# Five weight transfers of 128 rows, each split into one of 112 rows and two of 8 rows

## The chip, the core and the metric

The kernel runs on one NeuronCore of a Trainium2 chip. Times are microseconds (us) of the device for one execution of the whole layer. The core has a TensorE (PE), which multiplies, a VectorE (DVE), a ScalarE (ACT), a GpSimd (POOL), a SyncE (SP), which here issues nearly all transfers, and 16 DMA engines, which carry them from HBM to SBUF. SBUF has 128 partitions, and a tile of 128 rows has one row in each.

## The reference

The layer is a gated convolution and a block-sparse attention side by side, and after them a mixture of experts. Only the last part touches the change. 256 tokens choose 4 of 32 experts each, and every expert has 1024 x 2048 weights for gate and up and 1024 x 1024 for down, in float32:

```python
def moe(hn, router_w, router_b, w_gate_up, b_gate_up, w_down, b_down):
    ...
    def expert_block(args):
        xb, e = args
        gu = xb @ w_gate_up[e] + b_gate_up[e]
        gate = jnp.minimum(gu[:, :D_FF], SWIGLU_LIMIT)
        up = jnp.clip(gu[:, D_FF:], -SWIGLU_LIMIT, SWIGLU_LIMIT)
        act = (up + 1.0) * (gate * jax.nn.sigmoid(SWIGLU_ALPHA * gate))
        return act @ w_down[e] + b_down[e]
```

All 32 experts are computed, so all their weights, 403 MB, go through SBUF once.

## The kernel before, in words

The first stage, up to about 300 us, computes the mixers. The second goes through the experts in order, 0 to 31. An expert's weights come in six units of 128 rows x 4096 float32, 2 MiB each: four of gate and up (units 0 to 3) and two of down (units 4 and 5). A row of a unit is 16 KB, is contiguous in HBM, and goes to one partition of SBUF. Eleven buffers of this size (`BUFFERS`) are used in turn, and unit `i` (counted over all experts) takes place `i % 11`.

SP runs `load_expert_unit` for one unit after another. Ahead of each it waits until TensorE has finished with the unit that had this buffer eleven units before (`unit_used`). A transfer adds 16 to the semaphore `buffer_in` of its place when it has landed. TensorE waits in `wait_expert_unit` ahead of the first matmul of each unit and then runs the unit's 8 matmuls (L889 for gate and up, L949 for down; the trace shows 16 entries a unit). Between the units stand the gather of the next expert's tokens (L835), the scatter of the last one's result (L868, L870), transposes (L862, L934) and biases (L852). Unit 5 of an expert is the second half of its down product (`v == 1`): the last that TensorE reads for this expert. Only in the last expert are two of the units loaded in two parts (`LAST_IN_PARTS`).

Two other kinds of traffic use the same DMA engines in the second stage: blocks of TensorE's instructions (queue q8) and of the other engines' instructions (q14). Once, near 274 us, a small table is loaded between two units: `b_down`, 32 rows of 4 KB into 32 partitions (L529, issued at 267.5 us, behind the expert unit issued at 267.1 us and ahead of the one issued at 268.0 us).

Of the kernel before, what the change touches and what calls it, by code (L numbers as in the profile page):

```python
# [30 lines left out]
P = 128  # L31
# [80 lines left out]
EXPERT_UNITS = GU_UNITS + DOWN_UNITS  # L112
BUFFERS = 11
LAST_IN_PARTS = (GU_UNITS - 1, EXPERT_UNITS - 1)

BUFFER_ORDER = (8, 2, 3, 7, 0, 9, 1, 4, 5, 6, 10)
LATE = 4
# [41 lines left out]
def build(nc, x, table, norm_mix_g, w_in, conv_w, w_conv_out, w_attn_out, w_out, norm_ffn_g, router_w,  # L159
          router_b, w_gate_up, b_gate_up, w_down, b_down, norm_final_g, out):  # L160
    with ExitStack() as ctx:
# [3 lines left out]
        def sem(name):  # L165
            return ctx.enter_context(nc.semaphore(name))
# [141 lines left out]
        b_hi_ready = sem("b_hi_ready")  # L308
        b_lo_ready = sem("b_lo_ready")
        last_part_in = {u: sem(f"last_part_in{u}") for u in LAST_IN_PARTS}  # L310
        buffer_in = [sem(f"buffer_in{i}") for i in range(BUFFERS)]
        zeroed = sem("zeroed")
        warm_zeroed = sem("warm_zeroed")
# [72 lines left out]
        def place(it, u):  # L386

            if isinstance(it, int) and it < EXPERTS:
                i = it * EXPERT_UNITS + u
                return i % BUFFERS, i // BUFFERS + 1  # L390
            i = LAST_FIRST + u
            return i % BUFFERS, it + (i // BUFFERS + 1 - (EXPERTS - 1))

        def buffer_of(it, u):
            return buffers[BUFFER_ORDER[place(it, u)[0]]]

        def in_parts(it, u):

            return isinstance(it, int) and it == EXPERTS - 1 and u in LAST_IN_PARTS

        def wait_expert_unit(eng, it, u):

            at, loads = place(it, u)
            eng.wait_ge(buffer_in[at], loads * 16)

        def taken(tile):

            by_act = MIX_UNITS[tile][0] in BY_ACT
            count = sum((m[0] in BY_ACT) == by_act for m in MIX_UNITS[:tile + 1])
            return (taken_act if by_act else taken_dve), count  # L410
# [28 lines left out]
        def _(sp):  # L439
# [47 lines left out]
            def load_expert_unit(it, e, u):  # L487
                at = place(it, u)[0]
                if u < GU_UNITS:
                    src = w_gate_up[bass.ds(e, 1), u * 2 * P:(u + 1) * 2 * P, :].rearrange(  # L490
                        "e (p r) n -> p (e r n)", r=2)
                else:
                    v = u - GU_UNITS
                    src = w_down[bass.ds(e, 1), v * 4 * P:(v + 1) * 4 * P, :].rearrange(
                        "e (p r) n -> p (e r n)", r=4)
                if in_parts(it, u):
                    sp.dma_start(buffer_of(it, u)[:, 0:UNIT], src[:, 0:UNIT]).then_inc(last_part_in[u], 16)
                    sp.dma_start(buffer_of(it, u)[:, UNIT:], src[:, UNIT:]).then_inc(buffer_in[at], 16)
                else:
                    sp.dma_start(buffer_of(it, u)[:], src).then_inc(buffer_in[at], 16)  # L500

# [4 lines left out]
            def start(r):  # L506
# [4 lines left out]
                def load_first(i):  # L511
                    load_expert_unit(0, 0, i) if i < EXPERT_UNITS else load_expert_unit(1, 1, i - EXPERT_UNITS)
# [27 lines left out]
            def body(r, e):  # L540
                it = r * EXPERTS + e
                for u in range(EXPERT_UNITS):
                    if isinstance(it, int):
                        i = it * EXPERT_UNITS + u
                        if i < BUFFERS:
                            continue
                        if i == BUFFERS + LATE:
                            sp.wait_ge(h_moved, 1)
                            sp.wait_ge(hg_ready, 2 * TT)
                            sp.wait_ge(squared, 1 + 2 * TT)  # L550
                            load_expert_unit(*divmod(BUFFERS - 1, EXPERT_UNITS)[:1], *divmod(BUFFERS - 1, EXPERT_UNITS))
                        sp.wait_ge(unit_used, N_MIX + i - BUFFERS + 1)
                    else:
                        sp.wait_ge(unit_used, it * EXPERT_UNITS + (N_MIX + u + 1 - EXPERT_UNITS))
                    load_expert_unit(it, e, u)
# [54 lines left out]
        def _(pe):  # L610
# [267 lines left out]
            def body(r, e):  # L878
# [17 lines left out]
                for u in range(GU_UNITS):  # L896
                    if in_parts(it, u):
                        pe.wait_ge(last_part_in[u], 16)
                        for b in range(2):
                            gate_up(u, 0, b)  # L900
                    wait_expert_unit(pe, it, u)
                    if u < GU_UNITS - 1:
                        for r2 in range(2):
                            for b in range(2):
                                mm = gate_up(u, r2, b)
                    else:
                        for b in range(2):
                            for r2 in range(1 if in_parts(it, u) else 0, 2):
                                mm = gate_up(u, r2, b)
                            if b == 0:  # L910
                                mm.then_inc(gate_summed, 1)
                    mm.then_inc(unit_used, 1)
                    if u == 0 and first_expert:
                        flip_weights()
                    if u == 1:
                        if first_expert:
                            pe.wait_ge(logit_step, 2)
                        gather(g + 1, it)
                    if u == 2:
                        flip_gathered(g + 1)  # L920
# [35 lines left out]
                for v in range(DOWN_UNITS):  # L956
                    parts = in_parts(it, GU_UNITS + v)
                    if parts:
                        pe.wait_ge(last_part_in[GU_UNITS + v], 16)
                        for n in range(2):  # L960
                            for r2 in range(2):
                                down(v, r2, n)
                    wait_expert_unit(pe, it, GU_UNITS + v)
                    if v == 0:
                        for q in range(2):
                            for n in range(2):
                                for h in range(2):
                                    mm = down(v, 2 * q + h, n)
                    else:
                        for n in range(2):  # L970
                            for r2 in range(2 if parts else 0, 4):
                                mm = down(v, r2, n)
                            if n == 0:
                                mm.then_inc(y0_summed, 1)
                    mm.then_inc(unit_used, 1)
# [563 lines left out]
```

## Time and profile before

| | us |
|---|---|
| median of three runs | 1220.25 |
| the three runs | 1218.93, 1220.25, 1222.46 |
| the profiled execution | 1218.52 |
| its span, first to last instruction | 1216.3 |
| TensorE busy in the span | 1187.0 (98%) |
| weights moved, mean rate over the span | 454.09 MB, 373 GB/s |

The profiled execution took 2.2 us more than its span, and 1.7 us less than the median. TensorE is busy nearly all the time and the DMA engines are as well from about 330 us on. So neither share alone says which of the two sets the end; the views by stage and the chain of waits do.

### The profile page before, as it was taken

How to read it: one execution, taken by the hardware profiler on the slowest of the kernel's cores; microseconds unless marked ns; L12 is line 12 of the kernel's file. 1: busy time of each engine (PE TensorE's matmuls, PEld its weight loads, DVE VectorE, ACT ScalarE, POOL GpSimd, SP SyncE). 2: the span in 40 equal slices, each digit the busy share in tenths (PEclk: the TensorE clock that was granted, in tenths of full speed). 3: DMA queues.
4: the chain of work that ended last, by engine and by line, in shares of the span. 5: the costliest groups of instructions: out<-in, count | busy, mean ns of one | idle time of the engine just before them, and what ended most of it. 6: DMA issues, size and time to landing. Idle time of an engine off the chain costs nothing.

```text
span 1216.3 us, 14379 instructions
## 1 busy us (share of the span) xinstructions
PE 1187.0 (98%) x6170; PEld 593.0 (49%) x6170; DVE 328.0 (27%) x646; ACT 298.6 (25%) x488; POOL 154.8 (13%) x60
## 2 busy tenths in 40 slices
PE   9999999999999999999999999999999999999997
PEld 8988898785333333433333333334333333333333
DVE  5647932353111112111221111122111211111112
ACT  6855544433111111111111111111111111111112
POOL 4553276762000000000000000000000000000000
PEclk9999999999999999999999999999999999999999
DMA  9964445779999999999999999999999999999994
GB/s 328 299 196 148 130 149 183 248 277 385 426 427 429 427 426 429 425 428 429 427 427 425 429 429 425 428 428 427 428 429 426 429 427 427 428 427 428 429 424 198
DMA packets 65681, 454.09 MB, mean 373 GB/s; under 512 B 6577, under 2 KB 27185, under 8 KB 40785
## 3 DMA queue, kind: packets, MB, share of 16 engines
q1 hardware_dynamic: 65472, 452.89, 91.1%
q8 instruction: 50, 0.82, 0.3%
q10 hardware_dynamic: 144, 0.26, 0.1%
q14 instruction: 15, 0.11, 0.0%
HBM read 452.09 MB, written 1.05 MB: 373 GB/s over the span
## 4 chain that ended last, share of the span: by engine, by line
PE 75%; DMA 16%; DVE 4%; ACT 2%; POOL 1%; issue 1%; another core or an unknown queue 0%; SPq 0%; DVEq 0%; ACTq 0%
PE ps L889 29%; DMA buffer<-in_w_gate_up 16%; PE ps L949 15%; PE ps L707 9%; PE ps L684 7%; PE ps L835 4%; PE ps L868 2%; PE ps L870 2%; PE ps L852 2%; PE ps L934 1%; PE ps L862 1%; ACT area_a L1167 1%; POOL w_lo L579 1%; DVE w_lo L1214 1%; DVE rows L1294 0%
## 5 line engine op out<-in xcount | busy, mean ns | idle before, releaser
L889 PE MATMUL ps<-buffer,area_a 128*64 128x512 f32 x2048 | 461.0, 596 | 9.9 <-DMA buffer<-in_w_gate_up 9.2
L889 PEld LDWEIGHTS ps<-buffer,area_a 128*64 128x64 f32 x2048 | 140.3, 137 | 297.9 <-issue 273.3
L949 PE MATMUL ps<-buffer,area_a 128*64 128x512 f32 x1024 | 227.0, 595 | 4.3 <-DMA buffer<-in_w_down 0.6
L579 POOL TENSOR_TENSOR w_lo<-ring,w_hi 128x1024 fp32r<-128x1024 f32 x44 | 139.7, 3176 | 128.6 <-ACT w_hi L1011 117.5
L1458 DVE TENSOR_SCALAR area_a<-ps 128x512 f32<-128x512 f32 x32 | 22.1, 692 | 443.0 <-PE ps L889 443.0
L949 PEld LDWEIGHTS ps<-buffer,area_a 128*64 128x64 f32 x1024 | 70.3, 137 | 135.5 <-issue 126.0
L1474 DVE SCALAR_TENSOR_TENSOR y_lo<-ps,small,y_hi 128x512 fp32r<-128x512 f32 x64 | 48.1, 751 | 275.5 <-ACT y_hi L1173 245.4
L1011 ACT CAST w_hi<-ring 128x2048 fp32r<-128x2048 f32 x43 | 82.2, 1911 | 97.6 <-PE ps L707 61.8
L684 PE MATMUL ps<-a_hi,w_hi 128*128 128x256 f32 x320 | 91.8, 287 | 0.8 <-POOL w_lo L579 0.8
L1158 ACT COPY area_a<-ps 128x512 f32<-128x512 f32 x32 | 18.8, 586 | 294.8 <-PE ps L835 294.8
L684 PE MATMUL ps<-a_lo,w_hi 128*128 128x256 f32 x320 | 90.5, 283 | 0.0
L684 PE MATMUL ps<-a_hi,w_lo 128*128 128x256 f32 x320 | 90.5, 283 | 0.0
L1214 DVE TENSOR_TENSOR w_lo<-ring,w_hi 128x1024 fp32r<-128x1024 f32 x43 | 59.7, 1388 | 85.0 <-ACT w_hi L1011 84.9
L1160 ACT ACTIVATE area_a<-area_a 128x512 f32<-128x512 f32 x32 | 20.2, 631 | 198.0 <-DVE area_a L1458 198.0
L835 PE MATMUL ps<-n_tok,tab 128*64 128x512 f32 x264 | 62.3, 592 | 0.5 <-DVE tab L1419 0.5
L1173 ACT ACTIVATE y_hi<-ps,small 128x512 fp32r<-128x512 f32 x32 | 22.0, 688 | 165.9 <-PE ps L949 165.9
L684 PEld LDWEIGHTS ps<-a_hi,w_hi 128*128 128x128 f32 x320 | 61.3, 192 | 2.7 <-issue 1.7
L684 PEld LDWEIGHTS ps<-a_lo,w_hi 128*128 128x128 f32 x320 | 61.3, 192 | 0.0
L684 PEld LDWEIGHTS ps<-a_hi,w_lo 128*128 128x128 f32 x320 | 61.3, 192 | 0.0
L868 PE MATMUL ps<-y_hi,scat_sb 128*128 128x512 f32 x128 | 53.9, 421 | 0.9 <-ACT y_hi L1175 0.9
L870 PE MATMUL ps<-y_lo,scat_sb 128*128 128x512 f32 x128 | 50.6, 396 | 0.0
L707 PE MATMUL ps<-w_hi,a_hi 128*128 128x512 f32 x128 | 50.0, 391 | 0.2 <-DVE w_lo L1214 0.2
(160 smaller groups left out, 1005.9 us busy)
## 6 DMA issues: line engine op xcount, KB each, us to landing
buffer<-in_w_gate_up SPq DMA_DIRECT2D x127, 2048.0 KB, 31.9
buffer<-in_w_down SPq DMA_DIRECT2D x63, 2048.0 KB, 31.6
ring<-in_w_in SPq DMA_DIRECT2D x31, 1024.0 KB, 6.5
ring<-in_w_conv_out SPq DMA_DIRECT2D x4, 1024.0 KB, 5.0
ring<-in_w_attn_out SPq DMA_DIRECT2D x4, 1024.0 KB, 5.1
ring<-in_w_out SPq DMA_DIRECT2D x4, 1024.0 KB, 5.0
buffer<-in_w_gate_up SPq DMA_DIRECT2D x2, 1024.0 KB, 46.6
buffer<-in_w_down SPq DMA_DIRECT2D x2, 1024.0 KB, 44.1
```

What stands on the lines that cost most here:

```text
L579: pool.tensor_tensor(w_lo[n % AHEAD][:, UNIT // 2:], ring[:, n % RING, UNIT // 2:], w_hi[n % AHEAD][:, UNIT // 2:].bitcast(F32), ALU.subtr ...
L684: mm = pe.matmul(ps[:, bank, m * COLS:(m + 1) * COLS], w_parts[wp][:, k, m * P:(m + 1) * P], x_parts[xp][:, k, :], start=(k + m + wp + xp ...
L707: mm = pe.matmul(ps[:, bank, :], x_parts[xp][:, KH * half + k, t * P:(t + 1) * P], w_parts[wp][:, k, :], start=(half + k + xp + wp == 0), ...
L835: mm = pe.matmul(ps[n * SLOTS:(n + 1) * SLOTS, XG, :], onehot[:, t, :], n_tok[:, t, n * HALF:(n + 1) * HALF], start=(t == 0), stop=(t == T ...
L852: pe.matmul(ps[h * SLOTS:(h + 1) * SLOTS, GATE + b, :], pick[rows, h, :], b_gu[rows, :], start=True, stop=False, skip_group_check=True)
L868: pe.matmul(ps[:, 4 + 2 * t + n, :], scat_sb[:, t, :], y_hi[:, n, :], start=False, stop=False, skip_group_check=True)
L870: return pe.matmul(ps[:, 4 + 2 * t + n, :], scat_sb[:, t, :], y_lo[:, n, :], start=False, stop=True, skip_group_check=True)
L889: mm = pe.matmul(ps[h * SLOTS:(h + 1) * SLOTS, GATE + b, :], xg_t[:, 2 * (u % 2) + r2, (u // 2) * SLOTS:(u // 2 + 1) * SLOTS], buffer_of(i ...
L949: return pe.matmul(ps[h * SLOTS:(h + 1) * SLOTS, Y0 + n, :], act_t[:, r2, v * SLOTS:(v + 1) * SLOTS], buffer_of(it, GU_UNITS + v)[:, lo:lo ...
L1011: act.copy(w_hi[n % AHEAD][:], ring[:, n % RING, :]).then_inc(hi_done, 1)
L1214: dve.tensor_tensor(w_lo[n % AHEAD][:, 0:UNIT // 2], ring[:, n % RING, 0:UNIT // 2], w_hi[n % AHEAD][:, 0:UNIT // 2].bitcast(F32), ALU.sub ...
L1474: dve.scalar_tensor_tensor(out=y_lo[:, n, :], in0=ps[:, Y0 + n, :], scalar=w_slot[:, 0:1], in1=y_hi[:, n, :].bitcast(F32), op0=ALU.mult, o ...
```

## The change

Experts 6, 11, 16, 21 and 26 are marked. Their unit 5 is no longer one transfer of 128 rows. It is one of the rows 0 to 111 and two more of 8 rows each, rows 112 to 119 and 120 to 127. Only eight of the sixteen DMA engines carry each of those small ones. Bytes, buffers and order of the units stay as they were. TensorE waits, ahead of the first matmul on such a unit, for three semaphores instead of one.

```diff
+UNEVEN_EXPERTS = (6, 11, 16, 21, 26)
...
+        eight_in = [sem(f"eight_in{i}") for i in range(2)]
...
+        def uneven(it, u):
+
+            return isinstance(it, int) and it in UNEVEN_EXPERTS and u == EXPERT_UNITS - 1
+
         def wait_expert_unit(eng, it, u):
 
             at, loads = place(it, u)
             eng.wait_ge(buffer_in[at], loads * 16)
+            if uneven(it, u):
+                for i in range(2):
+                    eng.wait_ge(eight_in[i], 16 * (UNEVEN_EXPERTS.index(it) + 1))
...
+                elif uneven(it, u):
+                    sp.dma_start(buffer_of(it, u)[0:P - 16], src[0:P - 16]).then_inc(buffer_in[at], 16)
+                    for i in range(2):
+                        few = slice(P - 16 + 8 * i, P - 8 + 8 * i)
+                        sp.dma_start(buffer_of(it, u)[few], src[few]).then_inc(eight_in[i], 16)
                 else:
                     sp.dma_start(buffer_of(it, u)[:], src).then_inc(buffer_in[at], 16)
```

On SP's queue this is the place of expert 6 before the change: its units 3 to 5 and the first two of expert 7. A row names the line, the buffer written, the source and rows x columns.

```order
L500 DMA buffer_50<-in_w_gate_up 128x4096 [waits unit_used]
L500 DMA buffer_53<-in_w_down 128x4096 [waits unit_used]
L500 DMA buffer_54<-in_w_down 128x4096 [waits unit_used]
L500 DMA buffer_55<-in_w_gate_up 128x4096 [waits unit_used]
L500 DMA buffer_72<-in_w_gate_up 128x4096 [waits unit_used]
```

The same place of the changed kernel, where the lines stand 14 further down:

```order
L514 DMA buffer_50<-in_w_gate_up 128x4096 [waits unit_used]
L514 DMA buffer_53<-in_w_down 128x4096 [waits unit_used]
L509 DMA buffer_54<-in_w_down 112x4096 [waits unit_used]
L512 DMA buffer_54<-in_w_down 8x4096 x2
L514 DMA buffer_55<-in_w_gate_up 128x4096 [waits unit_used]
L514 DMA buffer_72<-in_w_gate_up 128x4096 [waits unit_used]
```

One issue has become three; the two new ones wait for nothing and stand ahead of expert 7's first unit.

On TensorE, in the changed kernel, the two down units of expert 6 and what follows them:

```order
L963 MATMUL ps<-buffer_53,area_a 64x512 [waits buffer_in7,xg_t_ready,act_t_ready]
L963 MATMUL ps<-buffer_53,area_a 64x512 x7
L963 MATMUL ps<-buffer_54,area_a 64x512 [waits eight_in1,eight_in0,buffer_in8]
L963 MATMUL ps<-buffer_54,area_a 64x512 x7
L866 MATMUL ps<-tab,pick 64x512 [waits scat_ready,pick_ready,bias_in]
```

The third row waited for `buffer_in8` alone; nothing else on this engine is changed.

## Rows read from the trace of the kernel before

**Rows 1.** Busy time by stage, with TensorE's granted clock, DMA share and rate:

```profile
core 0: us, PE busy (x) PEld busy (x) DVE busy (x) ACT busy (x) POOL busy (x), PEclk, DMA share, GB/s
330.00:430.00 100.00, 99.65 (x480) 37.58 (x477) 17.87 (x42) 14.32 (x27) 0.00 (x0) 1.00 1.01 427
...
930.00:1030.00 100.00, 97.66 (x474) 37.34 (x472) 20.18 (x47) 16.11 (x31) 0.00 (x0) 1.00 1.01 427
1030.00:1130.00 100.00, 95.25 (x456) 34.89 (x452) 16.10 (x39) 13.11 (x25) 0.00 (x0) 1.00 1.01 427
```

**Rows 2.** The chain of waits from 400 us: start, length, what (x matmuls):

```profile
432.56 7.09 PE ps L949 x32
...
460.46 7.09 PE ps L949 x32
```

**Rows 3.** The same chain from 938 us on:

```profile
991.53 3.68 PE ps L949 x16
...
995.23 48.01 DMA buffer<-in_w_gate_up
...
1050.30 3.70 PE ps L949 x17
1053.99 47.97 DMA buffer<-in_w_gate_up
```

**Rows 4.** The DMA view of 330 to 430 us: packets, queues, issues with us to landing:

```profile
DMA packets 2940, 42.75 MB, mean 427 GB/s; under 512 B 330, under 2 KB 330, under 8 KB 330
...
q8 instruction: 4, 0.07, 0.3%
...
buffer<-in_w_gate_up SPq DMA_DIRECT2D x15, 2048.0 KB, 13.9
```

**Rows 5.** The DMA view of 1000 to 1100 us, issues with us to landing:

```profile
buffer<-in_w_gate_up SPq DMA_DIRECT2D x13, 2048.0 KB, 49.8
```

**Rows 6.** Waits of the whole span: us in total, times, longest:

```profile
PEld ps L889 <- DMA buffer<-in_w_gate_up: 20.6, 23, 2.0
...
PE ps L889 <- DMA buffer<-in_w_gate_up: 9.2, 16, 1.2
...
PEld ps L949 <- DMA buffer<-in_w_down: 3.2, 7, 1.4
```

**Rows 7.** The chain of waits at the end, from 1150 us:

```profile
1112.72 47.98 DMA buffer<-in_w_gate_up
...
1191.24 2.75 PE ps L889 x12
...
1199.05 7.11 PE ps L949 x32
```

**Rows 8.** Busy time by stage around the landing of the 32 rows of `b_down`:

```profile
270.50:273.50 3.00, 3.00 (x15) 2.49 (x14) 0.94 (x2) 0.06 (x1) 2.01 (x1) 1.00 0.98 421
273.50:276.50 3.00, 3.00 (x15) 2.49 (x14) 1.12 (x1) 1.85 (x1) 1.07 (x1) 1.00 0.99 344
276.50:279.50 3.00, 3.00 (x15) 2.49 (x14) 1.38 (x3) 0.72 (x2) 3.00 (x2) 1.00 1.01 431
```

**Rows 9.** DMA queues of the whole span: packets, MB, share of 16 engines:

```profile
q8 instruction: 50, 0.82, 0.3%
```

**Rows 10.** The same of 330 to 1195 us:

```profile
q8 instruction: 32, 0.52, 0.2%
```

**Rows 11.** SP's own waits, whole span: us in total, times, longest:

```profile
SPq L500 <- PE ps L889: 455.8, 117, 14.0
SPq L500 <- PE ps L949: 255.7, 56, 10.1
```

**Rows 12.** Issues of `w_down` units, ns min/median/max, first and last start us:

```profile
L500 SPq DMA_DIRECT2D buffer<-in_w_down x63: 327/328/6256, 267.1 to 1149.7; - x63
```

## The prediction, made before the changed kernel ran

> **What bounds the kernel now.** I read the busy time by stage first. From 330 us on TensorE and the DMA engines are both full: TensorE 99.65 of 100 us at 330 to 430 us, the DMA share 1.01 at 427 GB/s [rows 1]. Later the picture parts: the DMA stays at 1.01 and 427 GB/s, TensorE falls to 97.66 and 95.25. So the DMA never rests and TensorE begins to. The chain of waits says what each needs for an expert. Early, where the chain is TensorE's own work, the down matmuls of neighbouring experts start at 432.56 and 460.46 us: 27.90 us an expert [rows 2]. Late they start at 991.53 and 1050.30 us, two experts apart, which is 29.39 us each, and the chain runs through transfers of 48 us from issue to landing [rows 3]. Six units of 2 MiB at 427 GB/s are 6 x 4.91 = 29.47 us: the late pace is the DMA's.
>
> The time to landing tells the same story from the other side. It is 13.9 us at 330 to 430 us [rows 4] and 49.8 us at 1000 to 1100 us [rows 5], where the eleven buffers give a cycle of 11 x 4.9 = 54 us. At first the weights lie ready some 40 us ahead of use; each expert eats 1.5 us of that, and from about 930 us there is nothing left and TensorE waits, 20.6 + 9.2 + 3.2 = 33.0 us in all [rows 6]. The end hangs on it: the chain's last transfer was issued at 1112.72 us, TensorE works through what had landed, and the last gate and up product ends at 1194 us [rows 7]. Hence the rule for this kernel: the DMA queue has been busy without a gap since 330 us, so what delays it anywhere between 330 and 1190 us arrives at the end almost whole. The lead that TensorE has in the middle hides a delay there and then only; it doesn't return it.
>
> **A unit, engine by engine.** Of 2,940 packets in 100 us, 330 are small ones and 2,610 carry 42.75 MB: 16.4 KB each, one row of a unit [rows 4]. The 100 us hold 20.4 units, so 330 small ones are 16 a unit, one from each engine, and an engine carries 8 rows. At 427/16 = 26.7 GB/s a row takes 16,384/26,700 = 0.614 us, and eight take 4.91 us. TensorE can start on a unit only when the slowest engine has delivered. Unevenness between engines is therefore not an average: the engine with most work sets the pace.
>
> **The change, part by part.**
>
> SP issues ten transfers more, at 0.33 us each (median of the down units, [rows 12]). SP waits for TensorE 455.8 and 255.7 us [rows 11], and the queue holds 13.9 us or more of work [rows 4], so this costs nothing; without that cover it would be 3.3 us.
>
> TensorE waits for two semaphores more, five times, ahead of the second down unit. They wait on rows of the same unit, so what they cost is the rows' own delay, counted next. Behind the waiting matmul stand the bias of the next expert and its gate and up units, and what comes after in program order.
>
> The split moves rows between engines. With 112 rows over sixteen engines each has seven, 7 x 0.614 = 4.30 us. The two small transfers give one row each to eight engines, and I take these to be the same eight both times. If a row there takes its usual 0.614 us, those eight have nine rows and the other eight seven. The eight are 0.61 us late per marked expert and 3.07 us after five; nothing in between lets them catch up, as every other unit is dealt evenly.
>
> What a row costs in a transfer of 8 rows is not in the trace. The low end is 0.614 us. The nearest row for the other end is the only transfer into few partitions in this stage: `b_down`, 128 KB into 32 partitions. In the 3 us around it the rate fell to 344 GB/s from 421 before and 431 after, at a share of 0.99 [rows 8], so engines were occupied and moved less. Against 427 that is 83 GB/s x 3 us = 249 KB, or 0.58 us of the whole queue, beside the 0.31 us that its own bytes would take: 0.89 us for 128 KB, 147 GB/s, 4.6 GB/s for each of 32 partitions. A transfer of 8 rows has the same 128 KB for a quarter of the partitions. At 4.6 GB/s each they take 36.8 GB/s, and it lasts 3.56 us instead of 0.61. I take this end, since `b_down` differs from the new transfers only in going to 32 partitions and not to 8, while the low end comes from transfers that fill all 128.
>
> By it a marked expert costs the eight engines 4.30 + 2 x 3.56 - 4.91 = 6.51 us, and five cost 32.5 us.
>
> A rule of the Trainium skill weighs on the same point. Its page SBUF — State Buffer, section on Door 1, the DMA port swizzle, says that a transfer's rate goes by how many of SBUF's 16 ports its partitions reach, 27.2 GB/s a port, and that four neighbouring partitions share one. By it eight rows reach two ports, 54.4 GB/s, and last 2.41 us; the five experts would cost 5 x (4.30 + 4.82 - 4.91) = 21 us, an estimate from that page, against 32.5 us by the row.
>
> Against this stands slack. TensorE's instructions come over the same engines: 50 blocks took 0.3% of 16 engines over 1216.3 us [rows 9], 58.4 us, or 1.17 us a block. 32 of them fall between 330 and 1195 us [rows 10]. Spread over all engines they delay all alike. If they all fall on one half of the engines, that half is 32 x 1.17/8 = 4.7 us late at the end, and if the rows are added to the other half, its first 4.7 us are free. The trace doesn't tell engines apart. I take the 4.7 us off in full, because the price from `b_down` leans high: part of its dip may be the unit behind it getting under way.
>
> Sum: 1218.5 us of the profiled execution, whose span is 1216.3, plus 32.5 less 4.7 gives 1246.3 us. That execution is 1.7 us below the median, within the spread of the three runs (1218.9 to 1222.5), so I say 1246.
>
> **The rivals.** A measurement of this kernel can tell about 0.3%, 3.7 us, from no change.
>
> Rival A, the same time: a row costs 0.614 us wherever it goes. For it speaks that nothing but one 128 KB table shows a loss; against it, that table. Then the end moves by +3.07 us if the eight with nine rows are those that were last, giving 1221.6, and by up to -3.07 if the eight with seven rows were last, giving 1215.4. Both lie within 3.7 us of where it was.
>
> Rival B, faster: as A with the late half relieved, and besides the later of the relieved engines get through their instruction blocks sooner. It ends below 1214.9 only if the gain exceeds 3.7 us, while five rows less are worth 3.07. It decides if the engines that come last are all among those with seven rows and the 4.7 us of lateness is theirs. I see no row for more.
>
> Rival C, slower by little: the 112 rows aren't dealt seven to each; rows keep the engine that they have in a transfer of 128, so most engines still have eight, and the loaded eight have ten. Then five experts cost 5 x 2 x 0.614 = 6.1 us without any crowding: 1224.7.
>
> Rival D: the two small transfers go to different halves. Each engine then has eight rows again, and uncrowded the change does nothing, 1218.5. The Trainium skill, DMA: Bandwidth & Descriptors, section Why a DMA increments its semaphore by 16, says that the queues of SP use the lowest-numbered k engines, with k the largest number up to 16 that divides the rows. By that it is the same eight both times and D falls; no row here shows it.
>
> **How the numbers follow.** Crowding as priced, 0.60; A and D together, 0.29; B, 0.03; C, 0.08. Crowding alone runs from 1229 (a third of 32.5 us) to 1258 (32.5 us with no slack, and some of the other engines' rows held up as well). The predicted time is its 1246. For 8 in 10 the range must take in A and D, so it goes from 1217 to 1258. Slower is crowding and C, 0.68; same is A and D, 0.29; faster is B, 0.03.
>
> **What the profile after would show.** By my forecast the DMA rate dips in the stretch where each marked unit lands, far deeper than at `b_down`; TensorE's waits for `w_down` appear at L963 and its first waits for transfers come well before 930 us, and their total rises from 33.0 us to about 60. Under A or D the rate stays at 427 GB/s throughout, and the waits stay within 3 us of what they were. The forecast is wrong if an 8-row transfer costs what its bytes cost, or if the delayed engines have far more slack than the instruction blocks give them.

## Result and profile after

The change made the kernel slower by more than twice what I forecast. Median 1283.35 us in four runs (1277.61 to 1285.96) against 1221.27 in four of before (1218.93 to 1222.46): a ratio of 1.051, interval 1.0487 to 1.0532. That is 62 us more; the forecast was 1246, 26 to 28 us more, and its range ended at 1258.

Busy time by stage of the changed kernel, which answers [rows 1]; the columns are those of [rows 1], and the second row holds expert 6's marked unit:

```profile
330.00:430.00 100.00, 99.65 (x484) 37.28 (x478) 17.92 (x42) 13.68 (x26) 0.00 (x0) 1.00 1.01 428
440.00:480.00 40.00, 39.88 (x196) 14.45 (x194) 7.55 (x18) 5.95 (x11) 0.00 (x0) 1.00 1.01 351
930.00:1030.00 100.00, 88.41 (x402) 32.89 (x400) 15.76 (x36) 12.45 (x24) 0.00 (x0) 0.93 1.00 395
1030.00:1130.00 100.00, 81.81 (x372) 30.62 (x370) 15.66 (x36) 11.98 (x24) 0.00 (x0) 0.93 1.01 375
```

Nothing differs at 330 to 430 us. At 440 to 480 us the rate falls to 351 GB/s, while the share of busy DMA time stays at 1.01: the engines are as busy and move less. TensorE still works 39.88 of 40 us there, out of its lead. Late, when the lead is gone, it works 88 and 82 of 100 us where it worked 98 and 95. The granted clock is 0.93 on the mean of those stretches, where it was 1.00: parts of them, after waits for transfers, ran at 1.2 GHz in place of 2.4. That doesn't set the end: the last unit's last bytes landed at 1201.4 us before and at 1268.9 us now (my reading of the semaphore events), 67.5 us later, and the span grew by the same 67.5 (1216.3 to 1283.8). On its first engine that unit landed 48.4 us later (1193.2 and 1241.6); the distance from the first engine to the last grew from 8.2 to 27.3 us, and that is the other 19.

The rate over the span in 40 slices of 32.1 us shows where:

```profile
GB/s 320 296 189 148 122 170 190 232 366 389 426 425 429 426 332 428 428 428 426 315 428 427 429 390 331 428 428 427 363 333 427 428 428 348 343 427 427 428 371 56
```

Five dips, one for each marked expert, the later ones over two slices; between them the rate is back at about 427.

The DMA view of ten microseconds in the first dip, first of before, then of the changed kernel (packets; those under 8 KB are no rows; the second line is SP's queue with packets, MB and share of 16 engines):

```profile
DMA packets 292, 4.26 MB, mean 426 GB/s; under 512 B 32, under 2 KB 32, under 8 KB 32
...
q1 hardware_dynamic: 292, 4.26, 100.1%
```

```profile
DMA packets 171, 2.33 MB, mean 233 GB/s; under 512 B 29, under 2 KB 29, under 8 KB 29
...
q1 hardware_dynamic: 171, 2.33, 105.5%
```

This is the view to learn from. Before, 260 rows took 1.001 x 16 x 10 = 160.2 us of engine time, 0.616 us each. Now 142 rows take 168.8 us: 1.19 us each. All sixteen engines are occupied and a row lasts about twice as long; the shortest of the 142 took 0.99 us (my own count in the trace), where one of before takes 0.61. If some engines merely had nothing to do, the share would fall and the rows would stay at 0.61.

TensorE's waits, which answer [rows 6], sum to 124.7 us instead of 33.0:

```profile
PEld ps L903 <- DMA buffer<-in_w_gate_up: 63.9, 53, 5.8
PE ps L903 <- DMA buffer<-in_w_gate_up: 37.4, 34, 5.0
PE ps L963 <- DMA buffer<-in_w_down: 19.4, 4, 6.7
PEld ps L963 <- DMA buffer<-in_w_down: 4.0, 14, 0.3
```

These sums count some time twice, as a weight load and a matmul can wait at one time: TensorE's idle time in the whole span (span less busy time) grew from 29.3 to 75.6 us. Most of the waiting is for gate and up units, which the change doesn't touch: a delay in the queue is paid by whatever comes behind it. The chain of waits runs through its last transfer later, issued at 1199.43 us, where it was 1112.72 [rows 7]:

```profile
1199.43 49.84 DMA buffer<-in_w_gate_up
```

And SP still waits, which answers [rows 11], so its ten issues more are covered (the third row is the marked units):

```profile
SPq L514 <- PE ps L903: 380.2, 102, 16.1
SPq L514 <- PE ps L963: 216.4, 51, 10.1
...
SPq L509 <- PE ps L903: 24.2, 5, 8.8
```

### The profile page after: what moved, and what is told of

It reads as the page before. It is cut to its first block, busy times and chain, and to the rows that moved or that the text cites. A ratio compares the mean times of both kernels' runs of the same rounds, so it can differ in the third digit from the quotient of the medians.

```text
span 1283.8 us, 14394 instructions
## 1 busy us (share of the span) xinstructions
PE 1208.2 (94%) x6170; PEld 598.7 (47%) x6170; DVE 328.0 (26%) x646; ACT 298.2 (23%) x488; POOL 154.8 (12%) x60
## 4 chain that ended last, share of the span: by engine, by line
PE 66%; DMA 23%; DVE 4%; another core or an unknown queue 3%; ACT 2%; POOL 1%; issue 1%; SPq 0%; DVEq 0%; ACTq 0%
PE ps L903 25%; DMA buffer<-in_w_gate_up 23%; PE ps L963 12%; PE ps L721 8%; PE ps L698 7%; PE ps L849 3%; PE ps L882 2%; PE ps L866 2%; PE ps L884 1%; PE ps L876 1%; PE ps L948 1%; ACT area_a L1181 1%; POOL w_lo L593 1%; DVE w_lo L1228 1%
## 5 line engine op out<-in xcount | busy, mean ns | idle before, releaser
L903 PE MATMUL ps<-buffer,area_a 128*64 128x512 f32 x2048 | 470.0, 604 | 38.1 <-DMA buffer<-in_w_gate_up 37.4
L903 PEld LDWEIGHTS ps<-buffer,area_a 128*64 128x64 f32 x2048 | 141.2, 138 | 335.1 <-issue 268.6
L963 PE MATMUL ps<-buffer,area_a 128*64 128x512 f32 x1024 | 236.0, 614 | 23.1 <-DMA buffer<-in_w_down 19.4
L963 PEld LDWEIGHTS ps<-buffer,area_a 128*64 128x64 f32 x1024 | 73.8, 141 | 159.6 <-issue 149.4
```

Of the source, the lines that this page charges most:

```text
L903: mm = pe.matmul(ps[h * SLOTS:(h + 1) * SLOTS, GATE + b, :], xg_t[:, 2 * (u % 2) + r2, (u // 2) * SLOTS:(u // 2 + 1) * SLOTS], buffer_of(i ...
L963: return pe.matmul(ps[h * SLOTS:(h + 1) * SLOTS, Y0 + n, :], act_t[:, r2, v * SLOTS:(v + 1) * SLOTS], buffer_of(it, GU_UNITS + v)[:, lo:lo ...
```

## Experiments

Fifteen kernels. Medians of before, run beside them, were 1220.2 to 1221.2 us. "Slow rows" below are my own count in the trace: rows of 16 KB, each with its time above 0.614 us summed over one event and divided by 16, so as us for each engine.

### Which of the three transfers costs

Each of these leaves out part of the rows, as its expectation says.

**e1, the 112-row transfer alone:**

```diff
                     sp.dma_start(buffer_of(it, u)[0:P - 16], src[0:P - 16]).then_inc(buffer_in[at], 16)
-                    for i in range(2):
-                        few = slice(P - 16 + 8 * i, P - 8 + 8 * i)
-                        sp.dma_start(buffer_of(it, u)[few], src[few]).then_inc(eight_in[i], 16)
```

> The five marked units are loaded by the transfer of 112 rows alone; rows 112 to 127 keep an older unit's weights. Each engine then has seven rows instead of eight. Theory A, the 8-row transfers carry the whole price: the end comes 5 x 0.61 = 3.1 us earlier, about 1218 us. Theory B, the 112-row transfer itself is slow, because its rows do not fall to the engines as in a transfer of 128: most of the 62 us stay, 1260 to 1285 us. Theory C, the two share the price: 1225 to 1255 us.

Measured 1265.53 us, ratio 1.0368 (1.0302 to 1.0433). The transfer that I had counted as a gain of 0.61 us an expert carries 45 of the 62 us (8 us either way by the interval), though an eighth of the unit is missing. In its first dip:

```profile
DMA packets 190, 2.70 MB, mean 270 GB/s; under 512 B 25, under 2 KB 25, under 8 KB 25
...
q1 hardware_dynamic: 190, 2.70, 103.5%
```

165 rows in 165.6 us, 1.00 us each on the mean.

**e2 and e3, two 8-row transfers alone,** in place of unit 4, to neighbouring partitions (112 to 127) or four apart (0, 4, ... 28 and 32, 36, ... 60), from the same rows in HBM:

```diff
+                    sp.dma_start(buffer_of(it, u)[P - 16 + 8 * 0:P - 8 + 8 * 0], src[P - 16:P - 8]).then_inc(buffer_in[at], 16)
+                    sp.dma_start(buffer_of(it, u)[P - 16 + 8 * 1:P - 8 + 8 * 1], src[P - 8:P]).then_inc(eight_in, 16)
```

```diff
+                    sp.dma_start(buffer_of(it, u)[32 * 0:32 * 0 + 32:4], src[P - 16:P - 8]).then_inc(buffer_in[at], 16)
+                    sp.dma_start(buffer_of(it, u)[32 * 1:32 * 1 + 32:4], src[P - 8:P]).then_inc(eight_in, 16)
```

> In the five marked experts the first down unit, unit 4, gets only two transfers of 8 rows, into partitions 112 to 127; its other 112 rows are left out, and unit 5 is loaded whole. No 112-row transfer is in it. If an 8-row transfer costs what its bytes cost, eight engines save 4.91 - 1.23 = 3.7 us an expert and the others 4.9: 1197 to 1203 us. At the 3.56 us each that the prediction took: 5 x (7.12 - 4.91) = +11 us, 1232 us. If the small transfers carry the whole price of the change (12.5 us an expert, so 13.1 us for the two), +41 us, 1262 us.

> As the one before, the same 16 rows of weights and the same number of transfers, but each 8-row transfer goes to eight partitions four apart (0, 4 to 28, and 32, 36 to 60). The other rows are left out too. Theory neighbours: what costs is that the eight rows fall on neighbouring partitions; spread out they cost their bytes, 1197 to 1203 us. Theory overhead: a small transfer, or one on eight engines, has a price of its own wherever it goes: the same time as with neighbouring partitions, within 4 us.

Neighbours: 1218.01 us, 0.9973 (0.996 to 0.9986). Four apart: 1211.89 us, 0.9923 (0.9888 to 0.9958). Both miss what I had put down: 1197 to 1203 us for rows that cost only their bytes, 1232 by my price. They differ by 6 us, more than the 4 that a price independent of place allows. The DMA view of 450 to 456 us, neighbours first:

```profile
DMA packets 105, 1.21 MB, mean 202 GB/s; under 512 B 31, under 2 KB 31, under 8 KB 31
...
q1 hardware_dynamic: 104, 1.20, 102.0%
```

```profile
DMA packets 185, 2.57 MB, mean 429 GB/s; under 512 B 28, under 2 KB 28, under 8 KB 28
...
q1 hardware_dynamic: 185, 2.57, 100.7%
```

73 rows of 1.34 us against 157 of 0.616. Bytes, engines, transfers and source are the same, only the destination partitions differ: the price of an 8-row transfer is where its rows go, not that it is small. The times understate it. Four apart, the DMA is no longer the bound at the end:

```profile
1030.00:1130.00 100.00, 99.65 (x484) 37.18 (x482) 18.01 (x42) 14.19 (x27) 0.00 (x0) 1.00 1.00 426
1130.00:1195.00 65.00, 63.91 (x310) 25.35 (x308) 13.33 (x30) 11.93 (x23) 0.00 (x0) 1.00 0.80 340
```

TensorE works 99.65 of 100 us and the DMA share falls to 0.80, so its gain is cut off by TensorE's own pace. The slow rows of the neighbours come to 3.0 to 3.6 us an event.

### Fewer rows, uneven load, or place

**e4, 64 + 64 rows,** everything loaded, the same load on each engine:

```diff
-                    sp.dma_start(buffer_of(it, u)[0:P - 16], src[0:P - 16]).then_inc(buffer_in[at], 16)
...
+                    sp.dma_start(buffer_of(it, u)[0:P // 2], src[0:P // 2]).then_inc(buffer_in[at], 16)
+                    sp.dma_start(buffer_of(it, u)[P // 2:], src[P // 2:]).then_inc(eight_in[0], 16)
```

> The marked units are loaded as two transfers of 64 rows; nothing is left out, sixteen engines have four rows of each, eight in all, so no engine has more work than another. Theory unevenness (the engine with most rows sets the pace) and theory overhead: no change, 1219 to 1224 us. Theory partitions: each half goes to half of the partitions; at the 4.6 GB/s a partition of the prediction each takes 3.56 us instead of 2.45, so 5 x 2.2 = +11 us, 1232 us; by two engines at a time on four neighbouring partitions up to 5 x 4.9 = +25 us, 1246 us.

1264.86 us, 1.0362 (1.0328 to 1.0396): as much as the 112 rows, with no unevenness at all, and 19 us above the most that I had put down.

**e5, the same two transfers with even and odd rows:**

```diff
+                    sp.dma_start(buffer_of(it, u)[0:P:2], src[0:P:2]).then_inc(buffer_in[at], 16)
+                    sp.dma_start(buffer_of(it, u)[1:P:2], src[1:P:2]).then_inc(eight_in[0], 16)
```

> Two transfers of 64 rows again, as in the 64 + 64 kernel that took 44 us more than before, but the first has the even rows of the unit and the second the odd ones, so that if rows are dealt to engines in order, each engine writes to the same eight partitions as in a transfer of 128 rows. All bytes, two transfers a unit and four rows a transfer and engine are the same. Theory P (what costs is that engines write to partitions that are another engine's in the transfers around): no loss, 1217 to 1225 us. Rival T (transfers of fewer than 128 rows, or two instead of one, are slow by themselves): 1255 to 1270 us.

1220.25 us, 0.9994 (0.998 to 1.0008). The whole loss is gone, with the same bytes, the same number of transfers and issues, and the same additional wait. 456 to 466 us, 64 + 64 first, then even and odd:

```profile
DMA packets 178, 2.33 MB, mean 233 GB/s; under 512 B 36, under 2 KB 36, under 8 KB 36
...
q1 hardware_dynamic: 178, 2.33, 104.3%
```

```profile
DMA packets 309, 4.28 MB, mean 428 GB/s; under 512 B 48, under 2 KB 48, under 8 KB 48
...
q1 hardware_dynamic: 309, 4.28, 100.5%
```

1.18 us a row against 0.616. So neither the height of 64 rows nor the second transfer costs anything here. The rows in HBM are taken in another order too in this pair; that it is the destination, e2 and e3 show for 8 rows, as they read the same ones. The Trainium skill has a map that fits, in SBUF — State Buffer, Door 1: the port that a DMA writes through follows bits 2 to 4 and bit 6 of the partition number, so partitions 0 to 63 reach eight ports of sixteen and no more than 0 to 31 do. By that, as an estimate, each half of 64 + 64 puts sixteen engines on eight ports, two on each, and a row lasts twice 0.614 = 1.23 us; the rows measure 1.18. All even partitions reach sixteen ports, and they measure 0.616. The Trainium skill, DMA: Bandwidth & Descriptors, The descriptor swizzle, adds that in a transfer of 128 rows each engine has the eight partitions of one port. The trace doesn't name engines; that rows of 128-row transfers take 0.616 us agrees. That ports are the cause is the explanation which fits the runs; no view shows a port.

**e6, seven transfers of 16 rows, eight partitions apart, and two of 8:**

```diff
+                    for i in range(7):
+                        rows = slice(i, P, 8)
+                        sp.dma_start(buffer_of(it, u)[rows], src[rows]).then_inc(buffer_in[at] if i == 0 else few_in[i % 2], 16)
+                    for i in range(2):
+                        few = slice(64 * i + 7, 64 * i + 64, 8)
+                        sp.dma_start(buffer_of(it, u)[few], src[few]).then_inc(few_in[i], 16)
```

> The uneven load alone: the unit goes as seven transfers of 16 rows eight partitions apart, one row for each engine, and two of 8 rows eight apart (in partitions 7, 15, ... 63 and 71, 79, ... 127). As in the change, eight engines have nine rows and eight have seven; only the last 8-row transfer can meet partitions of other engines. Theory P: the uneven load costs 5 x 0.614 us at most, and the last transfer a little, 1218 to 1228 us. Rival U (the uneven load is what costs in the change, at least the 17 us by which the change is slower than the 112-row transfer alone): 1236 us or more. Rival T (each small transfer costs a fixed time): nine transfers instead of three, over 1283 us.

1274.65 us, 1.0436 (1.0365 to 1.0506). It lies 47 us above P's range, and the reason that I give is the choice of partitions: by that map of the Trainium skill, bit 2 never changes in a transfer with rows eight apart, and half of the ports are left out. The number lies where U has it, but the rows are slow on all engines: 124 rows of 1.33 us in the ten microseconds (103.0% of 160 us). So it refutes neither P nor U, and e9 put the question again.

**e9, uneven load with all ports in use** (ten rows on eight engines, six on the others):

```diff
+                    sp.dma_start(buffer_of(it, u)[0:P:2], src[0:P:2]).then_inc(buffer_in[at], 16)
+                    for i in range(2):
+                        for lo, hi in ((32, 96), (0, 32), (96, P)):
+                            rows = slice(lo + 2 * i + 1, hi, 4)
+                            sp.dma_start(buffer_of(it, u)[rows], src[rows]).then_inc(few_in[i], 16)
```

> Uneven load with all sixteen groups of partitions in use: the marked units go as 64 even rows, then twice 16 rows (four apart, in partitions 32 to 95) and two of 8 rows (four apart, in 0 to 31 and in 96 to 127). Eight engines carry ten rows and eight carry six, more uneven than the nine and seven of the change. In the kernel with seven 16-row transfers eight apart, the rows took 1.2 us each: by the page's map of ports such rows reach eight of sixteen. Theory P (a row costs more only while two engines write to one group of partitions that share a port): the loaded engines lose 2 x 0.614 us a unit, up to twice that where a row meets the other half's port, and nothing if they are the early ones: 1218 to 1233 us. Rival U (the uneven load is what costs): twice the 17 us between the change and its 112-row transfer alone, 1255 or more. Rival T (a price for each transfer, as the seven small ones suggested): 1260 or more.

1239.15 us, 1.0158 (1.0137 to 1.0179): 6 us above P's range, 16 below U's and 21 below T's. More unevenness and more transfers than in the change cost a third of it. At 456 to 466 us:

```profile
DMA packets 278, 3.13 MB, mean 313 GB/s; under 512 B 87, under 2 KB 87, under 8 KB 87
...
q1 hardware_dynamic: 278, 3.13, 100.8%
```

The rows took 0.84 us each, so part of even this is rows that meet, more of them than I had counted. Another part is the uneven load itself: on its first engine the last unit landed 9.5 us later than before, on its last 20.6 us. The distance grew by 11 us, near the 12.3 that four rows more of 0.614 us in five units make.

**e10, 64 rows in partitions 32 to 95, then the two outer 32:**

```diff
+                    sp.dma_start(buffer_of(it, u)[32:96], src[32:96]).then_inc(buffer_in[at], 16)
+                    for i in range(2):
+                        few = slice(96 * i, 96 * i + 32)
+                        sp.dma_start(buffer_of(it, u)[few], src[few]).then_inc(eight_in[i], 16)
```

> The marked units go as the 64 rows in partitions 32 to 95, then 0 to 31, then 96 to 127. By the port map the middle 64 reach all sixteen ports, the two outer parts eight each. Theory P: half the price of 64 + 64 (where both parts reach eight ports, 44 us), 20 to 26 us: 1241 to 1247. If the dealing of the middle 64 rows puts two engines on one port at a time, as much as 64 + 64: 1265. Rival T (a price for each transfer of fewer than 128 rows): 66 us, 1287.

1249.09 us, 1.025 (1.0213 to 1.0287): 29 us where P said 20 to 26 and T 66. Three transfers in place of two cost less than 64 + 64. By the map half of the rows no longer share a port; this reason is argued, not shown.

**e11 and e12, expert 16's unit as sixteen 8-row transfers,** neighbours or four apart (the second edit is shown against the first):

```diff
+                    for i in range(16):
+                        few = slice(8 * i, 8 * i + 8)
+                        sp.dma_start(buffer_of(it, u)[few], src[few]).then_inc(eight_in, 16)
```

```diff
-                        few = slice(8 * i, 8 * i + 8)
+                        few = slice(i // 4 * 32 + i % 4, i // 4 * 32 + 32, 4)
```

> Only expert 16 is marked, and its unit 5 goes as sixteen transfers of 8 neighbouring rows: eight engines carry 16 rows, eight carry none. Theory P (8 neighbours reach two ports, so four engines share one and a row lasts 4 x 0.614 = 2.46 us): the eight engines need 39 us instead of 4.9, 1250 to 1262 us. Rival U (only the number of rows on an engine counts): 4.9 us, 1226. My forecast's price of 3.56 us a transfer: 16 x 3.56 - 4.91 = 52 us, 1273.

> As the last, but the eight rows of each transfer go four partitions apart: same transfers, same eight engines, same bytes. Theory P (eight ports, one for each engine; half of the rows may meet the other eight engines' ports): 4.9 to 10 us, 1222 to 1232. Rival U: 1226. Rival O (a fixed price for each small transfer or each eight-engine transfer): the same as with neighbours, over 1250.

Neighbours 1237.83 us, 1.0143 (1.0114 to 1.0173); four apart 1230.46, 1.0083 (1.0058 to 1.0108). The second is within P, at its upper end. The first isn't: P had 30 to 42 us and my price of 3.56 us a transfer 52; it is 17.6. By the semaphore events the sixteen landed from about 752 to 778 us, 1.6 us each. 760 to 770 us:

```profile
DMA packets 177, 1.87 MB, mean 187 GB/s; under 512 B 63, under 2 KB 63, under 8 KB 63
...
q1 hardware_dynamic: 177, 1.87, 102.9%
```

114 rows of 1.44 us, where four engines on one port would make 2.46. They come in two groups, 64 of 1.1 to 1.3 us and 46 of 1.7 to 1.9 (my own count), about twice and three times 0.614. Engines that stand apart write different transfers, and so different ports, at one time; that explanation is argued, not shown.

e11 also tells where the small transfers run. The first engine was through with the unit ahead at 751.1 us and with its eight rows of the unit behind at 760.4; the 9.3 us between have no room for eight rows more of 0.614 us. The last 8-row transfer landed at 778.4, and afterwards the engines stood 13.4 us apart, where it had been 3.5. So the small transfers stay on some of the engines and don't go to the two halves in turn.

### What sets the size

The same edit was not equally dear everywhere. **e7 and e8** mark one expert alone:

```diff
-UNEVEN_EXPERTS = (6, 11, 16, 21, 26)
+UNEVEN_EXPERTS = (6,)
```

```diff
-UNEVEN_EXPERTS = (6, 11, 16, 21, 26)
+UNEVEN_EXPERTS = (26,)
```

> The change in expert 6 alone, the first of the five. Theory P with growth (engines that the first event has pulled apart meet more often at the next, so the price of an event grows with those before it): the first is the cheapest, 6 to 10 us, 1226 to 1231. Rival E (each event costs the same): 62/5 = 12.4 us, 1233. Rival S (an early loss is hidden by the 40 us of weights that lie ready): 1220.

> The change in expert 26 alone, the last of the five. Theory P with growth by the events before it: as expert 6 alone, 6 to 12 us, 1226 to 1233. Rival G (the price grows with the time in the run, whatever came before it): about the 20 us by which the slowest engine falls back at this event in the change, 1238 to 1243. Rival E (each event the same): 1233.

Expert 6: 1226.55 us, 1.0044 (1.0029 to 1.0059), 5.4 us. Expert 26: 1234.16 us, 1.0092 (1.0072 to 1.0112), 13 us. Neither is hidden (S falls) and they differ (E falls). Expert 26 lies 1 us above the range of a price that grows only with the events before it, and 4 below that of one that grows with the time in the run. One thing that differs between the two places is how far the engines stand apart. From the first to the last engine's landing of one unit before was 2.2 us at 450 us and 6.8 at 1040 (semaphore events). In the change it goes up with each event, 2.8, 4.6, 8.1, 13.6, 18.9 us ahead of the five, and so do the slow rows of the events: 7.3, 8.7, 10.1, 12.1, 12.5 us.

Three kernels tell distance from place. SP waits for the unit ahead of the marked one to land whole, so that all engines begin the marked unit together: **e13** has that wait alone, at expert 26 in the kernel before; **e14** has it with the change in expert 26, **e15** with the change in all five.

```diff
+                    before, loads = place(it, u - 1)
+                    sp.wait_ge(buffer_in[before], 16 * loads)
```

> The kernel before with one wait more: ahead of expert 26's last down unit SP waits until the unit before it has landed whole, so that all sixteen engines begin the next unit together. It is the control for the next run. The queue stands idle from the last landing to the first bytes of the next unit: a lone unit takes 7.7 us from issue to landing, 4.9 of them bytes, so 2.8 us: 1221 to 1225 us by both theories.

> The change in expert 26 alone (13 us by itself), with the wait of the control ahead of the marked unit, so that the engines begin it together. Theory P with drift (the price grows with how far the engines stand apart when the rows come): as for expert 6 alone, 5.4 us, beside the 2.8 us of the wait: 1226 to 1231, and rows above 0.7 us add up to about 6 us for each engine, not 12. Rival G (the price grows with the time in the run): 13 + 2.8 us, 1235 to 1240, and 12 us of slow rows.

> The whole change with the wait ahead of each of the five marked units. Theory P with drift: five times 5.4 and five times 2.8 us, 1255 to 1268, which is less than the 1283 of the change although it waits more. Rival G: 62 us and five waits of 2.8 us more, 1290 to 1300.

The wait alone 1225.04 us, 1.0035 (1.0024 to 1.0045), which is 4.8 us where I had put 2.8; with the marked unit 1228.22, 1.0061 (1.0041 to 1.0081); all five 1266.1, 1.0368 (1.0348 to 1.0389). With the engines together the event at expert 26 costs 3.2 us beyond its wait (about 3 either way by the two intervals) instead of 13, and 6.3 us of slow rows instead of 12.4. The full change gets 17 us faster with five waits added. Its events then have 6.3 to 6.8 us of slow rows at all five places, where without the waits they rise from 7.3 to 12.5. Distance it is, and not the place. The number of slow rows tells how: the marked unit has 128 rows, and rows above 0.7 us are 207, 265, 318, 413 and 419 in the five events of the change, but 154 to 167 in each of e15. The farther apart the engines stand, the more rows of other units are held up with the marked one. Ten microseconds of the event, e8 (1050 to 1060 us) and e14 (1051 to 1061):

```profile
DMA packets 135, 1.79 MB, mean 179 GB/s; under 512 B 26, under 2 KB 26, under 8 KB 26
...
q1 hardware_dynamic: 135, 1.79, 99.8%
```

```profile
DMA packets 166, 2.31 MB, mean 231 GB/s; under 512 B 25, under 2 KB 25, under 8 KB 25
...
q1 hardware_dynamic: 166, 2.31, 106.6%
```

109 rows of 1.46 us against 141 of 1.21.

## Why the prediction was wrong

- **The bound** held: the DMA queue sets the end, and a delay in it arrives whole (last landing and span both +67.5 us). The free lead in the middle doesn't hide it: expert 6 alone shows in the time.
- **SP's ten issues and the two semaphores** at nothing: e5, with five issues and one semaphore more, is at 0.9994, which bears it out.
- **The sum, term by term**: the 112 rows stood in it at -3 us and measure about +45; the ten small transfers at +36 and measure about 17; the slack at -5 and there was none. Slower came true, but most of it by a term that I had as a gain.
- **The 112 rows: this step failed.** I wrote "With 112 rows over sixteen engines each has seven, 7 x 0.614 = 4.30 us", a gain of 0.61 us. Measured alone it is a loss of 45/5 = 9 us an expert. The step asked how many rows an engine carries and not where they go. I weighed crowding for 8 rows, took the usual row for 112, and never asked whether a transfer of another height keeps each engine on partitions of its own. How 112 rows are dealt isn't shown. If each engine takes seven in order, most of them cross from one group of four partitions into the next and meet a neighbour there; the 1.00 us a row of e1 bears that out without proving it.
- **The 8-row transfers**: the direction was right and rows in few partitions are slow. The size was too high: from the 112-row kernel to the change is 17 us (some 8 either way), 3.5 an expert, against 2 x 3.56 that I gave. Most of it goes into the distance between engines: from e1 to the change the last unit's first landing moves 4.2 us, and the distance at the end grows from 14.3 to 27.3 us. Two rows more on eight engines than on the others, at 0.614 us and in five units, would make 6.1 of these 13. In e11 one such transfer took 1.6 us. `b_down`'s dip [rows 8] was no measure of a lone transfer's length.
- **The slack of 4.7 us had the wrong sign.** I took the engines' distance as room. e8, e13 and e14 show that distance raises the price, from 3.2 to 13 us for the same unit. That, and the distance which each event adds, is why five events cost 62 us and not five times the 5.4 of the first.
- **The port rule**: I cited the Trainium skill, SBUF — State Buffer, Door 1, for the 8 rows alone, in its part on neighbours. Its part on partitions 0 to 63 agrees with e4's rows (1.18 us). It doesn't give e4's time: eight rows an engine in five units, each 0.614 us longer, make 25 us as an estimate, and 44 were measured; rows of other units were slow too.
- **The rivals**: A, B and C all had rows of 0.614 us and fall with the dips. D needs the small transfers in different halves, and e11 shows that they stay on some of the engines. Uneven load isn't the main cost either: e4 has none and costs 44 us, e9 has more of it than the change and costs 19.
- **The profile**: rate dips at each marked unit, waits at L963 and first waits for transfers well before 930 us (TensorE works 30.17 of 40 us at 750 to 790 us) were as I wrote. The waits sum to 124.7 us, not 60 (these sums count some time twice, as said above).

What stays open is the exact sum. Two engines on a port explain rows of 1.2 us. Rows of 1.3 to 1.5 us are means, in e11 of two groups, and I have no formula for how many engines meet, nor for the 6 us that e9 lies above its range.

## What to carry to other kernels

Split a large transfer by every second row, as e5 does, or by columns, so that it still reaches all groups of partitions; not into blocks of partitions. (Columns are how the last expert's two units are halved in the kernel before: the halves of 1 MiB land 2.5 us apart, at about full rate.) Before a split is called free because its bytes are the same, work out from its partitions how many engines write to one port at a time; here that gave the kind of the loss and not its size. A DMA share of 1.0 doesn't say that the rate is full: divide the engine time by the number of rows in a short window.

## What the runs showed that I had not expected

- A split into 64 + 64 rows, even in bytes and engines, costs 44 us in five units; by even and odd rows it costs nothing (0.9994).
- Two engines that meet slow both: rows went from 0.616 to 1.2 us on all engines at once, so units that the change doesn't touch were paid for as well.
- A wait that lets the queue run empty can pay: 1283 us without it, 1266 with it five times, though it costs 4.8 us by itself where nothing is split.
